# Five of 16 expert dots on TensorE in units 9 to 14, and top-k ranking straight from the scores

**Profile.** One profiled execution on the slowest core, in us unless ns is written; L12 is line 12 of the kernel. 1 busy time (PEld: TensorE's weight loads), 2 busy tenths in 40 slices (PEclk: granted clock), 3 DMA queues, 4 the chain that ended last, 5 costly groups with the idle time before them and its releaser, 6 DMA issues. The chain is left out here.

```text
span 3395.0 us, 36170 instructions
## 1 busy us (share of the span) xinstructions
PE 3168.5 (93%) x12774; PEld 2021.0 (60%) x12774; DVE 2055.7 (61%) x3562; ACT 651.2 (19%) x1206; POOL 1015.9 (30%) x622
## 2 busy tenths in 40 slices
PE   6999999999999999999999999889777778999996
PEld 2457666676757585877744444467666777444442
DVE  6544434444434344566675533688999997765667
ACT  2312122121212121211100000233333445100000
POOL 0011111020202020300000001266666664776675
PEclk8999999999999999999999999899888998999998
DMA  9764545445454536365464479699999998999997
GB/s 359 281 238 159 215 178 185 186 177 199 171 214 157 218 137 237 134 223 192 144 234 173 173 277 329 261 414 410 422 421 410 401 404 316 366 420 421 420 420 296
DMA packets 176745, 932.82 MB, mean 275 GB/s; under 512 B 24104, under 2 KB 38121, under 8 KB 94697
## 3 DMA queue, kind: packets, MB, share of 16 engines
q1 hardware_dynamic: 90778, 496.69, 39.1%
q0 software_dynamic: 73728, 402.69, 29.1%
q10 hardware_dynamic: 12112, 31.79, 2.4%
HBM read 908.81 MB, written 22.28 MB: 274 GB/s over the span
## 5 line engine op out<-in xcount | busy, mean ns | idle before, releaser
L1079 PE MATMUL ps<-mT,ring 128*128 128x256 f32 (+1 forms) x4096 | 1168.9, 446 | 1.1 <-PEq L216 1.1
L1079 PEld LDWEIGHTS ps<-mT,ring 128*128 128x128 f32 x4096 | 776.3, 190 | 386.8 <-issue 317.8
L711 POOL TENSOR_TENSOR dd<-mask_f,dt_g 128x1024 f32<-128x1024 f32 x16 | 30.3, 1896 | 933.0 <-DVE dt_g L981 932.4
L2853 PE MATMUL ps<-mT,turned_rows 128*128 128x128 f32 x2016 | 292.9, 299 | 16.6 <-ACT turned_rows L2347 15.8
L2262 POOL DMA_INDIRECT u_rows<-in_peer_u_dram,expert_indices x140 | 237.4, 1695 | 209.0 <-DVE expert_indices L2570 65.2
L2853 PEld LDWEIGHTS ps<-mT,turned_rows 128*128 128x128 f32 x2016 | 271.6, 211 | 31.4 <-issue 28.7
L2592 DVE CUSTOM_DVE_ANT_0 u_rows<-u_rows,yhy 128x2048 f32<-128x2048 f32 x106 | 239.8, 2288 | 27.6 <-DMA u_rows<-in_peer_u_dram,expert_indices 26.4
L871 DVE SCALAR_TENSOR_TENSOR conv<-ps,tap_g,conv 128x510 f32<-128x510 f32 (+1 forms) x48 | 33.8, 704 | 338.7 <-ACT conv L732 338.7
L2347 ACT COPY turned_rows<-ps 128x512 f32<-128x512 f32 x252 | 142.9, 586 | 400.0 <-PE ps L2845 399.7
L2653 DVE SCALAR_TENSOR_TENSOR turned_rows<-h_rows,expert_gate,turned_rows 128x1024 f32<-128x1024 f32 x124 | 159.6, 1290 | 80.4 <-DMA h_rows<-in_v_rest_dram,expert_indices 80.3
L2275 POOL DMA_INDIRECT h_rows<-in_v_rest_dram,expert_indices x130 | 176.6, 1358 | 95.6 <-DVE turned_rows L2653 55.3
(11 more groups left out here) (416 smaller groups left out, 4569.1 us busy)
## 6 DMA issues: line engine op xcount, KB each, us to landing
ring<-in_w_stream_dram SPq DMA_DIRECT2D x160, 1024.0 KB, 4.9
ada_tiles<-in_w_ada_dram SPq DMA_DIRECT2D x64, 1024.0 KB, 6.7
yhy<-in_v_dense_dram SPq DMA_DIRECT2D x128, 512.0 KB, 6.5
ring<-in_w_mix_dram SPq DMA_DIRECT2D x48, 1024.0 KB, 4.8
ring<-in_w_mod_dram SPq DMA_DIRECT2D x32, 1024.0 KB, 10.3
ring<-in_w_out_dram SPq DMA_DIRECT2D x32, 1024.0 KB, 7.2
rows<-cum_rows_scratch SPq DMA_DIRECT2D x16, 1536.0 KB, 12.9
ring<-in_w_q_dram SPq DMA_DIRECT2D x12, 1024.0 KB, 9.5
```

Source lines behind the costliest of these rows:

```text
L1079: mm = nc.tensor.matmul(ps[:, k % 4, 0:n], m.ring[:, slot, kt * P:(kt + 1) * P], m.mT[:, kt, 0:n], start=(kt == 0), stop=(kt == KT - 1))
L2853: mm = nc.tensor.matmul(ps[:, 2 + k % 2, 0:P], turned_rows[:, g, a * P:(a + 1) * P], m.mT[:, i, T + t * P:T + (t + 1) * P], start=(i == 0) ...
```

**Old kernel.**

- median of three runs: 3395.18 us
- the profiled execution's own time: 3396.72 us
- its span in the trace: 3395.0 us
- TensorE busy: 3168.5 us, 93%
- VectorE busy: 2055.7 us, 61%
- GpSimd busy: 1015.9 us, 30%
- ScalarE busy: 651.2 us, 19%
- dots on VectorE (L2592), three groups of slots: 239.8 + 115.7 + 81.1 us, x193
- mean DMA rate over the span: 275 GB/s

**Reference program.**

```python
def peer_ffn(h, p):
    q = _normalize((hf @ p['peer_wq']).reshape(t, 8, 256))
    s1 = jnp.einsum('thd,hkd->thk', q[..., :half], p['peer_subkeys'][:, 0])
    s2 = jnp.einsum('thd,hkd->thk', q[..., half:], p['peer_subkeys'][:, 1])
    v1, i1 = lax.top_k(s1, 16)
    v2, i2 = lax.top_k(s2, 16)
    cand_s = (v1[..., :, None] + v2[..., None, :]).reshape(t, 8, 256)
    best_s, pos = lax.top_k(cand_s, 16)
    idx = ...                       # 128 experts for each token
    gate = jax.nn.softmax(best_s, axis=-1)
    act = gelu(einsum('td,tkd->tk', hb, p['peer_u'][ib]))     # the dots
    out = einsum('tk,tkd->td', act * gb, p['peer_v'][ib])
```

**Modification.** In units 9 to 14 row 5 of the unit (the second row of step 1) goes to TensorE too, ahead of row 7. Its diagonal is taken by VectorE in the same step 1, after the step's two remaining dots and the diagonal of the step before. `rank_halves` reads `scores` in place and no longer copies a unit's scores first.

```diff
-        N_PE = UNITS * NB - 1
+        PE_ROWS = sorted([4 * k + 3 for k in range(UNITS * NB - 1)] + [TOPK * u + 5 for u in range(PH + 1, UNITS - 1)])
+        N_PE = len(PE_ROWS)
 
         def on_pe(j):
-            return j % 4 == 3 and j // 4 < N_PE
+            return j in PE_ROWS
+
+        def pe_rows(j):
+            return sum(i <= j for i in PE_ROWS)
+
+        def pe_rows_at(k):
+            return [n for n, j in enumerate(PE_ROWS) if j // 4 == k]
...
             if on_pe(j):
-                engine.wait_ge(turn_p, 4 * (j // 4) + 4)
+                engine.wait_ge(turn_p, 4 * pe_rows(j))
...
-                        if k < N_PE:
+                        for n in pe_rows_at(k):
                             for g in range(4):
-                                copy_quarter(k, g)
+                                copy_quarter(n, g)
...
                 def rank_halves(unit):
-                    n = cs.inc(nc.vector.tensor_copy(scan, scores[:, 2 * unit:2 * unit + 2, :]))
-                    after(n, 0)
+                    scan = scores[:, 2 * unit:2 * unit + 2, :]
...
-                        if k:
-                            take_diagonal(k - 1)
+                        for i in pe_rows_at(k - 1)[-1:] + pe_rows_at(k)[:-1]:
+                            take_diagonal(i)
...
-                        if k < N_PE:
-                            row_by_pe(k)
+                        for n in pe_rows_at(k):
+                            row_by_pe(n)
```

More of the change, by code:

```diff
@@ L1945, in block_ef @@
         iota = sb("iota", [P, TOPK])
-        cand, cand2, scan, scan2 = spare[:, 10, :], spare[:, 11, :], spare[:, 14, :], spare[:, 15, :]
-        scan, scan2 = (a.rearrange("p (a b) -> p a b", b=NKEY) for a in (scan, scan2))
+        cand, cand2, scan2 = spare[:, 10, :], spare[:, 11, :], spare[:, 15, :]
+        scan2 = scan2.rearrange("p (a b) -> p a b", b=NKEY)
         hot = spare[:, 12:14, :].rearrange("p s (a b) -> p s a b", b=TOPK)
@@ L2058, in block_ef @@
         TURN_BANK, SCORE_BANK = 6, 7
-        N_PE = UNITS * NB - 1
+        PE_ROWS = sorted([4 * k + 3 for k in range(UNITS * NB - 1)] + [TOPK * u + 5 for u in range(PH + 1, UNITS - 1)])
+        N_PE = len(PE_ROWS)
         PREP = 8
         def on_pe(j):
-            return j % 4 == 3 and j // 4 < N_PE
+            return j in PE_ROWS
[3 more added lines that the diff above has]
+            return [n for n, j in enumerate(PE_ROWS) if j // 4 == k]
         def dve_rows(j):
-            return j + 1 - min((j + 1) // 4, N_PE)
+            return j + 1 - pe_rows(j)
         N_DVE = dve_rows(ROWS - 1)
@@ L2337, in gelu @@
                     act.wait_ge(dot_v, dve_rows(TOPK * u + TOPK - 1))
-                    act.wait_ge(diag_v, min(NB * u + NB, N_PE))
+                    act.wait_ge(diag_v, pe_rows(TOPK * u + TOPK - 1))
                     if u:
@@ L2595, in take_diagonal @@
                 def take_diagonal(k):
-                    j = 4 * k + 3
+                    j = PE_ROWS[k]
                     n = j % TOPK
@@ L2841, in turn_quarter @@
                         pe.wait_ge(turn_a, 4 * k + g - 1)
-                    row = u_slot[slot_of(4 * k + 3)]
+                    row = u_slot[slot_of(PE_ROWS[k])]
                     for a in range(4):
@@ L2848, in dot_quarter @@
                 def dot_quarter(k, g):
-                    t = k // (NB * PH)
+                    t = PE_ROWS[k] // (PH * TOPK)
                     pe.wait_ge(turn_a, 4 * k + g + 1)
@@ L2857, in row_by_pe @@
                 def row_by_pe(k):
-                    j = 4 * k + 3
-                    await_row(pe, j)
+                    await_row(pe, PE_ROWS[k])
                     turn_quarter(k, 0)
```

**Effect.** Slower: a run takes 0.66% more time than it did.

The changed kernel took 3420.19 us, the median of five runs (3411.03 to 3422.50), against 3395.18 us before, also of five (3394.03 to 3400.63): a ratio of 1.0066, with a 95% interval of 1.0054 to 1.0077. It is slower. (Ratios here are taken over all the runs together, so they can differ from the quotient of the two medians, 1.0074 here.) In a second set of runs, again beside the kernel before on one chip, the medians are nearer: 3410.47 against 3394.30 us, 1.0046 (1.0032 to 1.0060); the two intervals overlap. The profiled execution's own time is 3422.50 us, beside a span of 3420.6.

A forecast was written before the change was run, and what follows sets the result against it. VectorE was taken to set the pace, DMA close behind. Per unit 6 + 0.3 - 2.28 - 0.29 made 3.7 us lost, 22 in all; half was kept, plus 11 us, giving 3406 us, range 3389 to 3420.

The forecast's parts named there:

- half of the sum: Units 9 to 14: of 22 us lost, half stays, plus 11 us, as rows land earlier and TensorE starts sooner.
- VectorE's relief: Units 9 to 14: a dot of 2.28 us and a copy of 0.29 go per unit; DMA caps the gain at 13 us.
- the case that the wait closes: Step 1, units 9 to 14: earlier rows let TensorE catch up fully; relief runs to the DMA cap, about 3384 us.
- the stage behind returns nothing: The later stage starts as much later as the units end, has its own limit, and gives none of the 11 us back.

**Why the forecast had the direction right, and what it mis-sized.**

The main cause of the measured loss: in step 1 of units 9 to 14 VectorE stands for the product of the row that was newly given to TensorE, which TensorE has hardly begun when VectorE asks for its diagonal, where the finished dots stand. It stood 27.3 us there in the trace of the changed kernel, 4.1 us on average in each of units 10 to 14. With the diagonal taken one step later, and nothing else changed, the kernel took 3399.87 us against 3396.77 before (1.0012). The changed kernel took 3410.47 against 3394.30 (1.0046) and 3420.19 against 3395.18 (1.0066), and with the copy put back, so that only the dots were moved, 3413.76 against 3396.77 (1.0052). So this handoff makes some three quarters of the loss or more.

The forecast was 3406 us, 11 us slower, with a range of 3389 to 3420. The two sets of runs were 25 and 16 us slower; 3420.19 lies 0.2 us above the upper end of the range, 3410.47 inside it. The direction and the mechanism were right, and the loss was put too low. Point by point:

- It said that VectorE would stand about 6 us in step 1, since TensorE is still at the last row, and then at its other work of the step (spreading the first token tile's coefficients), when VectorE begins, and its new row needs 6 to 7 us. That held: in the pass that was read TensorE began the new row 5.0 us after VectorE began the step, and took 6.2 us. VectorE lost 6.4 us a unit ahead of the new diagonal, in two parts: 2.4 us waiting for the row of its second dot, which the forecast did not have and which mostly shortened the stand, and 4.1 us standing for the product.
- It took a dot of 2.28 us and a copy of 0.29 off each unit, put 0.3 for the new diagonal and 6 for the stand on, and came to 3.7 us lost per unit, 22 us in six. The trace has VectorE busy 10.9 us less in five units, 2.2 each as forecast, and the five units 17.6 us longer, 3.5 each. That is near, and nearer than two traces can show: without any change of the dots the same five units differed by 3.3 us, and another wait of VectorE, 3.3 us that went, was not in the sum.
- It then gave half of the sum back, 11 us, because rows would land earlier, TensorE would start up to 3 us sooner, and VectorE's waits for rows would vanish. This is the term that was mis-sized. In units 10 to 14 TensorE began the last row ahead of step 1 no sooner: 3.4 to 3.6 us before VectorE began that step, where it had been 3.8 to 4.0, and in four of the five it still waited 2.4 to 3.2 us for its row. VectorE's waits for rows grew, from 2.0 to 14.4 us in the five units (11.8 of it just ahead of the stands), and transfers fell from 403 to 369 GB/s. The measured losses, 16 and 25 us, lie on either side of the 22 that the sum had before anything was given back.
- Why the rows came later is not settled. A row given to TensorE frees its slot later: with the diagonal taken a step later GpSimd waited 50.2 us for slots held by TensorE where it had waited 20.3 before, and 22.9 us for slots held by VectorE where it had waited 37.7. That the slots make this part was read from those waits and not taken away by itself.
- It allowed VectorE's relief up to 13 us before the transfers would cap it, and named 3384 us for the case that the wait closes. That was too much. With the dot left out and given to nobody, and the copy gone, the kernel took 3391.53 us against 3394.30, a ratio of 0.9993 that can't be told from 1 and allows 6 us at most: most of VectorE's relief came back as waiting for rows, at a DMA share of 1.00. With the wait closed by taking the diagonal later it took 3399.87, still no gain.
- It had nothing of the pair columns, a small transfer which TensorE's spreading needs from unit 9 on. In the first trace of the changed kernel it landed up to 41 us after issue, TensorE waited 11.6 us, and unit 9 took 57.7 us in place of 42.6. In the second trace TensorE's wait was 3.3 us, and 3.7 with the copy alone taken out, so a late landing also comes without the change. What the two sets of runs (3411 to 3422 and 3406 to 3416 us) owe to it stays open.
- That the stage behind returns nothing held, to about 1 us: the last diagonal came 26.9 us later, the end 25.6.

The Trainium skill, in "PSUM — Partial Sum Buffer", section "Engine vs sequencer instructions", calls VectorE's queue a strict FIFO. The trace agrees: work of the ranking which needs nothing of the product began only 0.3 us after the diagonal that VectorE had stood 4.89 us for.

**What to carry to other kernels.**

Work moved to another engine comes back through a handoff, here the diagonal. Before moving it, lay both engines' timelines of one step side by side: the time at which the helper can begin, plus its own time for the piece, must lie ahead of the moment at which the first engine asks for the result, or the asking must be put a step later. And an engine that is busy 95% of a stage is not its only limit if a queue is full beside it: leave the work out altogether in a run of its own, and see what relief would be worth before building it.

**What was not expected of the hardware.**

A small transfer issued amid the gathers has no steady landing: the 256 KB reloads of the pair columns landed between 10.3 and 40.8 us after their issue in the traces of this study. What delayed them was not looked into. The gathers themselves ran at 426 GB/s with a DMA share of 1.01 in the kernel before, from 2450 to 2495 us. The Trainium skill, in "DMA: Bandwidth & Descriptors", section "Specifications", gives a ceiling of 435 GB/s for the fabric on the side of SBUF; the trace agrees, staying 2% below. TensorE's granted clock, a mean between its two levels of 1.2 and 2.4 GHz with 1 for the higher, was 0.93 over the five units before and 0.95 in the changed kernel, where TensorE waited 17.8 us for rows in place of 36.1. What that was worth to the time was not tested; the new row still came after the moment at which it was wanted.
